# Two layers in one kernel: the seams around the first output projection rearranged (output weights in eight pieces, two pairs of transpose banks, keys stored without zero lanes, keys and values projected earlier)

### Which function is being tuned?

```
for layer in range(2):
    shift, scale, gate = split(silu(c) @ ada_w[layer] + ada_b[layer])
    h = x * (1 + scale) + shift
    y = mixer(h)                 # ends with einsum('bte,ed->btd', out, w_out), e = 2048, d = 1024
    x = layer_norm(alpha * x + (1 + gate) * y, ln_g[layer], ln_b[layer])

# layer 1, inside the mixer
proj = h @ w_in                  # q 2048 | k 256 | v 256 | z 2048 columns
s = q . k * 64**-0.5 + bias      # per head, blocks of 128 queries against 256 keys
p = softmax with a sink;  out = (p @ v) * silu(z)
```

### Which lines change?

- **Output weights of layer 0** come in eight pieces of 2 chunks (`wo0`), at units 16, 0, 4, 8, 28, 20, 24, 12. Piece 0 is issued in period 13, piece 1 in period 14, pieces 2 and 3 at the first place in period 15, pieces 4, 5 and 6 at the second, piece 7 at the third. Tile 0 waits for a piece at every second e.
- **x tiles and LayerNorm vectors** change places (unit 16 is given up by x tile 0), and SP issues x tile 0 only after `kt_ok` and `am_ok` reach 64, and tile 2 and the vectors after `o_ps` reaches 64.
- **Transpose banks**: tile tt uses banks 4, 5 (even) or 6, 7 (odd). `pe_tp(tt)` waits for ACT on tile tt-2 only. ACT does tp(tt-2) before norm(tt).
- **The first weight blocks of layer 1** are issued by POOL after LayerNorm tiles 2, 5 and 8.
- **Keys and values** are projected through banks 0 to 3 between and after the last transposes, each part as soon as its tokens are there; DVE evicts them (16 evictions). Only the first query block is made ahead of the mixer, through banks 6 and 7; the second is made in steps V = 0 to 3.
- **Keys** are stored without zero lanes: the two key heads of a group share the 128 partitions. The zero fills are gone, and a score matmul contracts over 64 partitions, `par` 0 over partitions 0 to 63 and `par` 1 over 64 to 127.
- Output weights of layer 1 move to other units, and the last piece is issued in step 20.

```diff
-        wo = [[bf16v(k, 4096).rearrange("p (c n) -> p c n", n=1024) for k in (0, 8, 20, 28)],
-              [bf16v(k, 4096).rearrange("p (c n) -> p c n", n=1024) for k in (53, 61, 69, 20)]]
+        wo0 = [bf16v(k, 2048).rearrange("p (c n) -> p c n", n=1024) for k in (16, 0, 4, 8, 28, 20, 24, 12)]
+        wo1 = [bf16v(k, 4096).rearrange("p (c n) -> p c n", n=1024) for k in (53, 61, 69, 37)]
...
-        kT = bf16v(20, 8192).rearrange("p (g t) -> p g t", t=T)
+        kT = bf16v(20, 4096).rearrange("p (g t) -> p g t", t=T)
...
+            if h == 13:
+                pool_wo0(0)
+            if h == 14:
+                pool.wait_ge(f_ps, 60)
+                pool.wait_ge(z_ps, 60)
+                pool_wo0(1)
             if h == 15:
                 pool.wait_ge(f_ps, 64)
                 pool.wait_ge(z_ps, 64)
-                pool_wo(0, 0)
+                pool_wo0(2)
+                pool.wait_ge(q_ps, 60)
+                pool.wait_ge(v_ps, 60)
+                pool_wo0(3)
...
             if h == 15:
+                pool.wait_ge(qt_ok, 62)
+                pool_wo0(4)
                 pool.wait_ge(g_ok, 64)
-                pool_wo(0, 2)
+                pool_wo0(5)
+                pool_wo0(6)
...
             if h == 15:
-                pool.wait_ge(qt_ok, 64)
-                pool_wo(0, 3)
                 pool.wait_ge(q_ps, 64)
                 pool.wait_ge(v_ps, 64)
-                pool_wo(0, 1)
+                pool_wo0(7)
...
+                if L == 0 and tt == 2:
+                    pool_w_sw(wkv, ld_kv, 4)
+                if L == 0 and tt == 5:
+                    pool_w_sw(wq1[0], ld_q1[0], 0)
+                if L == 0 and tt == 8:
+                    pool_w_sw(wz1[0], ld_z1[0], 5)
...
-            if tt > 0:
-                pe.wait_ge(h1_ok, 8 * tt)
+            if tt >= 2:
+                pe.wait_ge(h1_ok, 8 * (tt - 1))
             for dc in range(8):
-                mm = pe.transpose(banks[4 + dc // 4][:, (dc % 4) * 128:(dc % 4 + 1) * 128],
+                mm = pe.transpose(banks[4 + (tt % 2) * 2 + dc // 4][:, (dc % 4) * 128:(dc % 4 + 1) * 128],
...
+        def pe_kv_free(m):
+            if m < 4:
+                pe.wait_ge(gm_ok, 30 + (m // 2) * 2)
+            else:
+                pe.wait_ge(kv_ok, m - 3)
+
+        def pe_k(m, G, tb):
+            if m == 0:
+                pe.wait_ge(ld_kv, 16)
+            pe_kv_free(m)
+            pe.wait_ge(h1_ok, 32 * (tb + 1))
+            for dc in range(8):
+                mm = pe.matmul(banks[m % 4], wkv[:, dc, G * 128:(G + 1) * 128], hT[:, dc, tb * 512:(tb + 1) * 512],
+                               start=(dc == 0), stop=(dc == 7))
+            mm.then_inc(kv_ps, 1)
+
+        def pe_v(m, p):
+            pe_kv_free(m)
+            pe.wait_ge(h1_ok, 16 * (p + 1))
+            for k in range(2):
+                tt = 2 * p + k
                 for dc in range(8):
-                    mm = pe.matmul(banks[6 + tt % 2][:, 0:256], hT[:, dc, tt * 128:(tt + 1) * 128], wkv[:, dc, 256:512],
+                    mm = pe.matmul(banks[m % 4][:, k * 256:(k + 1) * 256], hT[:, dc, tt * 128:(tt + 1) * 128], wkv[:, dc, 256:512],
                                    start=(dc == 0), stop=(dc == 7))
-                mm.then_inc(vv_ps, 1)
+            mm.then_inc(kv_ps, 1)
...
                 mm = pe.matmul(banks[par].rearrange("p (i t) -> p i t", t=128),
-                               kT[:, (o // 2) * 2 + par, kc:kc + 128], q_, start=True, stop=True)
+                               kT[par * 64:par * 64 + 64, o // 2, kc:kc + 128], q_[par * 64:par * 64 + 64], start=True, stop=True)
...
-                if 4 <= V < 60:
+                if V < 60:
                     pe_q1((V + 4) // 16, ((V + 4) // 4) % 4, V % 4)
...
             for tt in range(16):
-                act_norm(0, tt)
                 if tt >= 2:
                     act_tp(tt - 2)
+                act_norm(0, tt)
+            act_tp(14)
+            act_tp(15)
...
-            dve.wait_ge(tp_ps, 16)
-            for i in range(4):
-                dve.wait_ge(st_x1[i], 64)
-            dve.memset(kT[64:128, 0::2, :], 0.0)
-            dve.memset(kT[0:64, 1::2, :], 0.0).then_inc(kz_ok, 1)
-            dve.memset(v1[:, :, :, 64:65], 1.0).then_inc(kz_ok, 1)
+            dve.memset(v1[:, :, :, 64:65], 1.0)
+            for m in range(16):
+                dve.wait_ge(kv_ps, m + 1)
...
```

More of the change, by code:

```diff
@@ L691, in pe_q1 @@
                 pe.wait_ge(ld_q1[o % 2], 16 * (o // 2 + 1))
-            if o == 0 and i == 0:
-                pe.wait_ge(h1_ok, 8 * (4 * tb + 4))
-            if n > 0:
+            if o == 0 and tb == 0:
+                pe.wait_ge(h1_ok, 128)
+                if i >= 2:
+                    pe.wait_ge(q1_ok, n - 1)
+            elif n > 0:
                 pe.wait_ge(q1_ok, n)
             for dc in range(8):
-                mm = pe.matmul(banks[6], wq1[o % 2][:, dc, i * 128:(i + 1) * 128], hT[:, dc, tb * 512:(tb + 1) * 512],
+                mm = pe.matmul(banks[6 + (i % 2 if n < 4 else 0)], wq1[o % 2][:, dc, i * 128:(i + 1) * 128], hT[:, dc, tb * 512:(tb + 1) * 512],
@@ L804, in pe_program @@
             pe_tp(13)
+            for m in range(4):
+                pe_k(m, m % 2, m // 2)
+            pe_tp(14)
+            for m in range(4, 6):
+                pe_k(m, m % 2, m // 2)
+            pe_v(6, 0)
+            pe_tp(15)
+            for p in range(1, 6):
+                pe_v(6 + p, p)
             for i in range(4):
                 pe_q1(0, 0, i)
-            pe_tp(14)
-            for i in range(4):
-                pe_q1(0, 1, i)
-            pe_tp(15)
-            pe_kv()
+            pe_k(12, 0, 3)
+            pe_k(13, 1, 3)
+            pe_v(14, 6)
+            pe_v(15, 7)
             pe_mixer1()
```

130 lines of the change are left out of this document (52 added, 78 removed).

### Where does the old version spend its time?

The page is one execution under the profiler, slowest core; times in us unless marked ns, Lnnn a source line. Parts: engine busy times, 40 slices in busy tenths (PEclk is TensorE's granted clock), DMA queues, the critical chain, the costliest instruction groups (busy, mean ns, idle before and its releaser), DMA issues.

```text
span 1376.7 us, 29100 instructions; the slowest of 8 cores (1365.4 to 1376.7 us)
## 1 busy us (share of the span) xinstructions
PE 1184.1 (86%) x9188; PEld 673.1 (49%) x9320; DVE 838.1 (61%) x1474; ACT 735.4 (53%) x1263; POOL 659.1 (48%) x516
## 2 busy tenths in 40 slices
PE   0289999999999999996498885879999999987995
PEld 0146666666666666664244442544445444443442
DVE  0137777777777777776164551166666666665775
ACT  1346766777667777773135534455555555541221
POOL 1035766777766777777265541011211212212877
PEclk9989999999999999998699998999999999999998
DMA  9913434434311111103953323010301102201443
GB/s 177 240 56 63 63 63 62 64 62 63 63 32 33 32 33 32 33 17 57 192 144 102 120 92 76 5 28 1 59 5 32 32 1 60 50 32 61 138 152 125
DMA packets 21029, 94.67 MB, mean 69 GB/s; under 512 B 3216, under 2 KB 3472, under 8 KB 16656
## 3 DMA queue, kind: packets, MB, share of 16 engines
q0 software_dynamic: 9216, 47.32, 20.8%
q1 hardware_dynamic: 11664, 45.48, 10.1%
HBM read 123.33 MB, written 16.78 MB: 102 GB/s over the span
## 4 chain that ended last, share of the span: by engine, by line
PE 61%; ACT 11%; DVE 9%; issue 9%; DMA 6%; POOL 3%; ACTq 0%; DVEq 0%; POOLq 0%; SPq 0%
PE pair L673 13%; PE pair L498 8%; PE pair L485 7%; PE pair L509 7%; PE pair L524 7%; ACT sb_arena L1014 6%; DMA sb_oT<-ada_w 3%; PE bank L697 3%; PE pair L749 3%; PE bank L732 3%; DVE sb_arena L1255 2%; DVE sb_arena L1247 2%; ACT sb_hT L959 2%; DMA sb_arena<-hg_w_out 2%; PE bank L537 1%
## 5 line engine op out<-in xcount | busy, mean ns | idle before, releaser
L673 PE MATMUL pair<-sb_arena,sb_oT 128*128 128x512 bf16 x1001 | 230.6, 389 | 15.0 <-DMA sb_arena<-hg_w_out 13.7
L337 POOL TENSOR_TENSOR sb_arena<-sb_arena,sb_den 128x512 f32<-128x512 f32 x64 | 66.7, 1042 | 283.4 <-DVE sb_den L1269 283.4
L673 PEld LDWEIGHTS pair<-sb_arena,sb_oT 128*128 128x128 bf16 x1024 | 102.5, 100 | 138.4 <-issue 25.9
L1247 DVE TENSOR_TENSOR sb_arena<-sb_arena 128x1024 bf16<-128x1024 bf16 x124 | 109.7, 885 | 54.6 <-ACT sb_arena L1014 54.6
L1014 ACT ACTIVATE sb_arena<-pair 128x1024 bf16<-128x1024 f32 x124 | 126.6, 1021 | 28.7 <-PE pair L749 27.4
L201 POOL TENSOR_TENSOR sb_arena<-sb_arena 128x512 f32<-128x512 f32 x64 | 68.1, 1064 | 149.8 <-DVE sb_arena L1094 145.0
L328 POOL TENSOR_TENSOR sb_arena<-sb_arena 128x1024 f32<-128x1024 f32 x32 | 80.7, 2523 | 120.4 <-ACT sb_arena L972 120.4
L697 PE MATMUL bank<-sb_hT,sb_arena 128*128 128x512 bf16 x493 | 120.5, 386 | 14.6 <-ACT sb_arena L983 13.3
L498 PE MATMUL pair<-sb_hT,sb_arena 128*128 128x512 bf16 x497 | 120.8, 386 | 8.7 <-ACT sb_arena L831 7.9
L524 PE MATMUL pair<-sb_arena,sb_hT 128*128 128x128 bf16 x2048 | 124.2, 221 | 0.0
L509 PE MATMUL pair<-sb_hT,sb_arena 128*128 128x512 bf16 x510 | 122.4, 383 | 1.1 <-DVE sb_arena L1085 0.2
(11 more groups left out here) (115 smaller groups left out, 2238.6 us busy)
## 6 DMA issues: line engine op xcount, KB each, us to landing
out<-sb_arena SPq DMA_DIRECT2D x32, 512.0 KB, 2.9
sb_oT<-ada_w POOLq DMA_DIRECT2D x12, 1024.0 KB, 15.3
sb_arena<-sw_w_in POOLq DMA_DIRECT2D x9, 1024.0 KB, 9.3
sb_oT<-xT SPq DMA_DIRECT2D x4, 2048.0 KB, 18.5
sb_arena<-hg_w_fz POOLq DMA_DIRECT2D x16, 512.0 KB, 9.1
...
```

The lines of the kernel that those rows point to most:

```text
L673: mm = pe.matmul(banks[(tt % 2) * 2 + nb], oT[:, e, tt * 128:(tt + 1) * 128], wo[L][e // 4][:, e % 4, nb * 512:(nb + 1) * 512], start=(e = ...
L1247: dve.tensor_tensor(p_, p_, Mk[o % 2][:, 1 - b, :, :].rearrange("p h t -> p (h t)"), ALU.mult).then_inc(pm1_ok, 1)
```

### How long did it take before?

| | us |
|---|---|
| median of 3 runs | 1376.48 (1374.65 to 1376.49) |
| the profiled execution, its own time | 1377.69 |
| its span, slowest core (core 6) | 1376.7 |
| spans of the other cores | 1365.4 to 1374.5 |
| mean granted TensorE clock, core 6 | 0.962 |

### What happened to the run time?

The kernel now needs 4.5% less time.

The changed kernel takes 1312.5 and 1314.0 us in its two comparable executions, against 1374.7 to 1376.5 before. The ratio is 0.9547, with a 95% interval of 0.9531 to 0.9562: 62 us less. The profiled execution took 1313.97 itself, with a span of 1312.9 on core 1, the slowest.

The account below looks back on a forecast made before the run. PE was taken to lose time waiting for output weights, in LayerNorm tiles and before layer 1's mixer. -13.65 + 0.5 (POOL's issues) - 17.4 - 34.0 + 1.0 = -63.55 gave 1313 us, range 1302 to 1329.

Parts of the forecast that it names:

- The tiles: LayerNorm tiles: two transpose bank pairs plus ACT's turned order (the two halves) cut 9.34 to 8.0 us each, -17.4 us.
- Rival 3: LayerNorm tiles: DVE's residual and POOL's passes collide on their shared port, each tile slips to 9.0 us; 1326 us, 8%.
- Seam 2: From tile 13's transposes to z of layer 1's step 0: 71.9 us falls to 37.9, -34.0 us.
- The wait for the output weights: PE's wait in layer 0's output tile 0: eight pieces in order of use remove it whole, -13.65 us.
- seam 1: From layer 0's first output matmul to tile 0's transposes, with the wait for the output weights; claimed -13.65 us.
- rival 2: Memory still decides at the output weights: last piece or LayerNorm vectors 4 to 9 us late; 1317 to 1322 us, 10%.
- Queries in steps 0 to 3: Layer 1's mixer: 32 query matmuls, 6.9 us, mostly fill PE's idle gaps in the first steps; +1.0 us.
- No zero lanes: Layer 1's mixer: half-array score pairs run faster but only lengthen PE's wait; 0 us, shape changes at most 0.03.
- Rival 1: Layer 1's mixer gets shorter, score pairs side by side and the ring shorter: 12.6 us less, 1300 us, 8%.
- the ring: Layer 1's steady step, exp to exp through DVE, POOL and ACT without PE; claimed to stay 5.45 us.
- rival 4: Each change of the array's shape drains PE, 0.17 us four times a step in the mixer: +25, 1338 us, 6%.
- Rivals 4 and 5: Mixer slower: shape changes drain PE (1338 us, 6%); or score pairs also lose all overlap (+88, 1401 us, 3%).

Follow-up runs that it names:

- e10: Changed kernel with one pair of transpose banks and ACT's old order (normalisation of tile tt before copies of tile tt-2) at once: 1331.9 to 1334.7 us.
- e1: Changed kernel with one pair of transpose banks (4, 5) instead of two, ACT keeping its new order: 1312.0 to 1313.5 us.
- e2: Changed kernel with two pairs of transpose banks but ACT's old order, normalisation of tile tt before copies of tile tt-2: 1312.4 to 1313.8 us.
- e8: Changed kernel with the edits of e4 and e9 together: 1304.4 to 1305.9 us.
- e9: Changed kernel with layer 1's weight blocks issued after LayerNorm tiles 0, 13 and 14 instead of 2, 5 and 8: 1310.7 to 1312.3 us.
- e4: Changed kernel with SP issuing x tiles 1 to 3 and the LayerNorm vectors only after the last output-weight piece has landed: 1309.2 to 1311.3 us.
- e6: Changed kernel with the second query block projected ahead of layer 1's mixer instead of in steps 0 to 3: 1324.4 to 1329.4 us.
- e3: Changed kernel with score matmuls contracting over all 128 partitions (other scores computed, serves for time alone): 1314.2 to 1315.6 us.

### Why was the prediction right, and which of its steps missed?

**The tiles: right in size, with another cause for what slips.** -17.4 forecast, -17.5 measured, and e10, with both halves undone, has the old 9.3 us per tile. The forecast priced the two halves as one; e1 and e2 show that either is enough. The forecast allowed 8.0 us per tile for a slip; the mean is 7.93. It named as what could slip POOL's and DVE's passes. That was not it: e8 and e9 have the same passes and 7.78 on every core. The slip is x tiles that land late, behind layer 1's blocks. The prediction had looked at those blocks, costed POOL's issue (0.6) and their own landing (in time), and not what they do to other transfers. Rival 3, the shared port, falls: DVE's long rows are still there (3.17 us for 1.23 in the rows ahead of e9, and 1.6 to 2.7 throughout e9), but in e8 and e9, where the x tiles come in time, PE waits for none of them.

**Seam 2: right.** 37.9 forecast, 37.31 measured with no wait; -34.5 on core 6, on which the forecast was made (0.5 beyond its bound of -34), and -32.3 in the mean, since the other cores had less to lose.

**The wait for the output weights: this is the step that was mis-sized.** The forecast was "the wait goes whole: -13.65"; 0 to 4.4 us of it stayed, over the 2 us that the forecast allowed on 5 of 8 cores, and with the slower clock behind it seam 1 gave 9.9 in the mean. The position was right (after 14 matmuls, on the last piece), the rate too optimistic: the forecast let the pieces land 19.7 us after the second group of issues; on core 1 they took 667.8 - 644.8 = 23.0 (POOL's row at 644.83 in the fence below). That is 3.3 late; PE was 1.0 faster through its 14 matmuls than assumed (5.33 for 6.3), and 0.5 of slack was there: 3.8 of wait, which the clock turns into 6.3. POOL's issues, in order of time on core 1, which answer:

```profile
634.02 1.13 POOL L271 DMA_DIRECT2D sb_arena<-hg_w_out  x2
644.83 1.66 POOL L271 DMA_DIRECT2D sb_arena<-hg_w_out  x3
651.75 0.60 POOL L271 DMA_DIRECT2D sb_arena<-hg_w_out  x1 [2.75 <-PE pair L544]
```

What the sum left out was SP's traffic in the same window, as e4 shows by removing it: x tiles and vectors. The prediction had them as the next thing to be late, and not as what makes the weights late. So rival 2's mechanism (memory still decides seam 1) is true, and costs 26.8 - 22.8 = 4.0 us in the mean, the lower end of its 4 to 9.

**Queries in steps 0 to 3: wrong in sign, small.** +1.0 was forecast for them and 0 for the scores; the mixer gave -1.6 for both. How it divides is open. Undone alone, the queries give back 1.1 (e6) and the scores 1.4 (e3), more than the whole. Against the kernel before, the mixer is only 0.2 shorter with the queries and without the half-array scores (e3), and 0.4 the other way round (e6). For the queries I had only counted the work that goes into the gaps. With the gaps filled the clock does not fall there any more (1.00 for 0.92), and z of step 1 takes 1.90 us, where before the change it took this (PE in order of time, kernel before, core 6):

```profile
896.81 0.95 PE L749 MATMUL pair<-sb_arena 128*128 128x512 bf16 x2 [2.65 <-ACT sb_arena L1014]
897.56 3.26 PE L732 MATMUL bank<-sb_arena,sb_hT 128*128 128x512 bf16 x8
```

e6 brings both the gap and the slow z back, with the new scores in place, so for the clock of these steps it is the queries and not the scores.

**No zero lanes: right in size, but not in the price of the changed shape.** 0 forecast; e3 says at most 1.4. The two matmuls of a pair do run side by side: 0.39 for both, the length of one. Rival 1's first half (side by side) is true and its second half (the ring gets shorter) is false, since PE was not in the ring. The Trainium skill, "TensorEngine Tiling (Array Packing)", section Overview, gives up to a factor of 2 for a contraction of 64 rows or fewer. The trace has 0.43 to 0.33 from a pair to what follows, a factor of 1.3, and none where the way into the pair counts too (2.16 and 2.15 us in e3's rows).

The forecast had at most 0.03 us for both changes of shape, from the earlier trace rows, which are for columns. Here the change into 64 rows costs 1.83 - 1.73 = 0.10 us, and the change back at most 0.33 - 0.21 = 0.12, the start-to-start distance less one matmul's. So rival 4's mechanism is there, at 0.10 to 0.12 of its 0.17 us a change. The Trainium skill's rule that a change of mode drains the array (the same page, Tiling Modes) fits with this, and no run shows whether a drain is what costs it. The price stayed without effect on the time because a pair side by side saves as much, and because PE waits in each step. Rivals 4 and 5 fall as forecasts of the time.

**The total** came within 1 us because the misses cancel, and that is luck. From the slowest core before (6) to the slowest after (1), the span went down by 63.8, and the forecast was 63.55. Seam 1 gave 8.8, 4.8 less than its term. Against that stand the start (-1.7 for +0.5), the tiles (-18.3 for -17.4), seam 2 (-34.5 for -34.0) and the rest (-0.4 for +1.0; the mixer -1.2, the stage behind it +0.8): 5.1 more than their terms. Of these the 1.7 of the start already stood between the two cores at 300 us, before any edit.
